# Half-tile signals, a last product in two parts and a store in five parts at the ends of a two-layer decoder trunk

### What is the reference?

```python
x = layer_norm(ALPHA * x + y, ln_g[i, 0], ln_b[i, 0])
f = moe_ffn(x, ...)          # 64 experts of width 256, 8 per token, and a shared one
x = layer_norm(ALPHA * x + f, ln_g[i, 1], ln_b[i, 1])
x = x + sigmoid(x @ ple_gate_w[i]) * (p[i] @ ple_w[i])
```

### Which lines change?

`over_done` is raised after each half of a tile, and the norm waits for its half. The fourth quarter of the gate product is computed in two parts of 256 columns, in both layers; the second of them goes to the bank of the first quarter. The sigmoid and VectorE follow these five parts, and the result is stored in these five parts.

```diff
+PLE_PARTS = [(0, 0, 512), (0, 512, 1024), (1, 0, 512), (1, 512, 768), (1, 768, 1024)]
...
-    USED[PIECE_PLE[_layer] + 4] = ("pg", 4 * (_layer + 1))
+    USED[PIECE_PLE[_layer] + 4] = ("pg", len(PLE_PARTS) * (_layer + 1))
...
-            for t in range(NT):
-                sp.wait_ge(sem("ple_done"), NT * (DEPTH - 1) + t + 1)
-                sp.dma_start(out[0, t * P:(t + 1) * P], x[:, t]).then_inc(sem("stored"), 16)
-            sp.wait_ge(sem("stored"), 16 * NT)
+            parts, rows_done = 0, 0
+            for t, lo, hi in PLE_PARTS:
+                if hi == D:
+                    rows_done += 1
+                    sp.wait_ge(sem("ple_done"), NT * (DEPTH - 1) + rows_done)
+                else:
+                    parts += 1
+                    sp.wait_ge(sem("ple_part"), (len(PLE_PARTS) - NT) * (DEPTH - 1) + parts)
+                sp.dma_start(out[0, t * P:(t + 1) * P, lo:hi], x[:, t, lo:hi]).then_inc(sem("stored"), 16)
+            sp.wait_ge(sem("stored"), 16 * len(PLE_PARTS))
...
-                            last.then_inc(sem("over_done"), 1)
+                                last.then_inc(sem("over_done"), 1)
...
                 def gate_product(q):
-                    t, half = q // 2, q % 2
+                    t, lo, hi = PLE_PARTS[q]
+                    to = acc[:, t, lo:hi]
+                    if q == len(PLE_PARTS) - 1:
+                        to = acc[:, 0, 0:hi - lo]
+                        pe.wait_ge(sem("sig_ready"), len(PLE_PARTS) * layer + 1)
                     for j in range(4):
...
                         for i in range(2):
-                            last = mm(acc[:, t, half * 512:(half + 1) * 512], xT[:, 2 * j + i, t * P:(t + 1) * P],
-                                      w[:, i, half * 512:(half + 1) * 512], start=(j == 0 and i == 0), stop=(j == 3 and i == 1))
+                            last = mm(to, xT[:, 2 * j + i, t * P:(t + 1) * P], w[:, i, lo:hi], start=(j == 0 and i == 0), stop=(j == 3 and i == 1))
                         if j == 3:
                             last.then_inc(sem("pg_full"), 1)
-                        elif q == 3:
+                        elif q == len(PLE_PARTS) - 1:
                             last.then_inc(rows_used, 1)
...
-                for q in range(4):
-                    act.wait_ge(sem("pg_full"), 4 * layer + q + 1)
-                    c = slice((q % 2) * 512, (q % 2 + 1) * 512)
-                    af(sig_o[:, q // 2, c], acc[:, q // 2, c], ACT.Sigmoid).then_inc(sem("sig_ready"), 1)
+                for q, (t, lo, hi) in enumerate(PLE_PARTS):
+                    act.wait_ge(sem("pg_full"), len(PLE_PARTS) * layer + q + 1)
+                    src = acc[:, 0, 0:hi - lo] if q == len(PLE_PARTS) - 1 else acc[:, t, lo:hi]
+                    af(sig_o[:, t, lo:hi], src, ACT.Sigmoid).then_inc(sem("sig_ready"), 1)
...
-                        elif half == 0:
-                            dve.wait_ge(sem("over_done"), NT * layer + t + 1)
+                        else:
+                            dve.wait_ge(sem("over_done"), 2 * NT * layer + 2 * t + half + 1)
...
-                for q in range(4):
-                    t, c = q // 2, slice((q % 2) * 512, (q % 2 + 1) * 512)
-                    ps = wait_full(dve, (layer, ("pw", q)))
-                    dve.wait_ge(sem("sig_ready"), 4 * layer + q + 1)
-                    free(tt(z[:, t, c], sig_o[:, t, c], ps[:, :], ALU.mult), (layer, ("pw", q)))
-                    wait_read(dve, (layer, ("pw", q)))
-                    last = tt(x[:, t, c], x[:, t, c], z[:, t, c], ALU.add)
-                    if q % 2:
+                for q, (t, lo, hi) in enumerate(PLE_PARTS):
+                    bank = (layer, ("pw", 2 * t + lo // 512))
+                    ps = wait_full(dve, bank)
+                    dve.wait_ge(sem("sig_ready"), len(PLE_PARTS) * layer + q + 1)
+                    last = tt(z[:, t, lo:hi], sig_o[:, t, lo:hi], ps[:, lo % 512:lo % 512 + hi - lo], ALU.mult)
+                    if hi % 512 == 0:
+                        free(last, bank)
+                        wait_read(dve, bank)
+                    else:
+                        step(last)
+                    last = tt(x[:, t, lo:hi], x[:, t, lo:hi], z[:, t, lo:hi], ALU.add)
+                    if hi == D:
                         step(last, sem("ple_done"))
+                    else:
+                        last.then_inc(sem("ple_part"), 1)
```

More of the change, by code:

```diff
@@ L1491, in tail @@
                 pe.wait_ge(sem("xT2_read_dve"), layer + 1)
-                gate_product(2)
-                gate_product(3)
+                for q in range(2, len(PLE_PARTS)):
+                    gate_product(q)
             mlstm()
```

### Where does the old version spend its time?

How to read it: one execution, slowest core, us unless ns; L and a number is a source line. 1 busy time by engine, 2 the same in 40 slices (tenths; PEclk the granted TensorE clock), 3 DMA queues, 4 the chain that set the end, 5 groups by cost and what they waited for, 6 DMA issues and landing times.

```text
span 1413.8 us, 26032 instructions
## 1 busy us (share of the span) xinstructions
PE 1318.4 (93%) x10823; PEld 843.3 (60%) x10858; DVE 490.4 (35%) x1294; ACT 249.7 (18%) x497; POOL 40.1 (3%) x78
## 2 busy tenths in 40 slices
PE   7999899999997998998999898999989989989988
PEld 6885655555564555653588675565546555646633
DVE  4344532323222331334223646323333122333233
ACT  2213211111011110111132642211101011111111
POOL 1000000000000000000100130000000000000000
PEclk9999999999999999999999999999999999999999
DMA  9833589999999999999953024799999999999970
GB/s 329 295 120 127 220 355 421 421 421 421 421 409 421 420 420 420 421 420 299 302 170 120 31 68 179 298 388 420 422 421 421 419 420 420 421 420 421 420 313 30
DMA packets 98876, 470.25 MB, mean 333 GB/s; under 512 B 24224, under 2 KB 42864, under 8 KB 45904
## 3 DMA queue, kind: packets, MB, share of 16 engines
q1 hardware_dynamic: 94832, 453.08, 79.8%
q0 software_dynamic: 3936, 15.63, 3.6%
HBM read 467.63 MB, written 1.05 MB: 332 GB/s over the span
## 4 chain that ended last, share of the span: by engine, by line
PE 79%; DMA 14%; DVE 4%; ACT 2%; issue 1%; SPq 0%; POOL 0%; DVEq 0%; ACTq 0%
PE work L1166 20%; PE work L1199 13%; DMA ring<-in_exp_w_down 11%; PE work L1153 10%; PE acc L1217 7%; PE work L819 6%; PE work L828 5%; PE acc L1479 4%; PE acc L854 4%; DMA ring<-in_exp_w_up 1%; PE work L1045 1%; PE work L1127 1%; PE acc L1137 1%; DMA ring<-in_mlstm_w_in 1%; PE work L1172 1%
## 5 line engine op out<-in xcount | busy, mean ns | idle before, releaser
L1166 PE MATMUL work<-ring,z 128*64 128x256 f32 (+1 forms) x4096 | 367.1, 391 | 28.0 <-DMA ring<-in_exp_w_up 27.8
L1166 PEld LDWEIGHTS work<-ring,z 128*64 128x64 f32 (+1 forms) x4096 | 225.4, 128 | 160.8 <-issue 53.2
L1199 PE MATMUL work<-ring,hid 128*64 128x512 f32 (+1 forms) x1024 | 193.2, 637 | 28.8 <-DMA ring<-in_exp_w_down 20.4
L1153 PE MATMUL work<-onehot,bufC 128*128 128x128 bf16 x1664 | 158.2, 226 | 0.0
L1153 PEld LDWEIGHTS work<-onehot,bufC 128*128 128x128 bf16 x1664 | 138.2, 147 | 14.6 <-issue 14.0
L1199 PEld LDWEIGHTS work<-ring,hid 128*64 128x64 f32 (+1 forms) x1024 | 58.3, 132 | 126.5 <-issue 112.8
L1153 PE MATMUL work<-onehot,bufA 128*128 128x128 bf16 x832 | 119.5, 225 | 0.0
L2207 DVE TENSOR_TENSOR silu<-silu,work 128x256 f32<-128x256 f32 x36 | 15.2, 421 | 262.7 <-ACT silu L1667 262.7
L1217 PE MATMUL acc<-bufB,hot_T 128*128 128x512 bf16 x264 | 88.7, 380 | 2.2 <-issue 1.9
L819 PE MATMUL work<-xT,ring 128*128 128x256 f32 x384 | 85.0, 384 | 2.2 <-DMA ring<-in_mlstm_w_in 2.0
L1153 PEld LDWEIGHTS work<-onehot,bufA 128*128 128x128 bf16 x832 | 86.6, 146 | 0.0
(11 more groups left out here) (383 smaller groups left out, 1256.5 us busy)
## 6 DMA issues: line engine op xcount, KB each, us to landing
ring<-in_exp_w_gate SPq DMA_DIRECT2D x130, 1024.0 KB, 17.5
ring<-in_exp_w_up SPq DMA_DIRECT2D x130, 1024.0 KB, 19.5
ring<-in_exp_w_down SPq DMA_DIRECT2D x130, 1024.0 KB, 19.3
ring<-in_mlstm_w_in SPq DMA_DIRECT2D x12, 1024.0 KB, 12.5
ring<-in_ple_gate_w SPq DMA_DIRECT2D x8, 1024.0 KB, 16.2
ring<-in_nsa_w_in SPq DMA_DIRECT2D x6, 1024.0 KB, 7.9
ring<-in_mlstm_w_out SPq DMA_DIRECT2D x4, 1024.0 KB, 12.2
ring<-in_nsa_w_in SPq DMA_DIRECT2D x16, 256.0 KB, 5.2
```

Of the source, the lines that this page charges most:

```text
L1153: ins = mm(dst, x_part[s][:, t, k::KD], onehot[:, hot, t, 0:n_slots], start=(s == 0 and t == 0), stop=(s == 2 and t == NT - 1))
L1166: last = mm(ps[slots, col:col + FF], xg[:, k, slots], wk, start=(k == 0), stop=(k == KD - 1))
L1199: ins = mm(banks[half][b * size:(b + 1) * size, :], turned[:, c:c + size], wk, start=(k == 0), stop=(k == 1))
```

### What were the times without the change?

| what | value |
|---|---|
| median of 3 runs | 1415.52 us (1414.24 to 1419.42) |
| the profiled execution: its time, and its span | 1415.57 us, 1413.8 us |
| busy share of the span: TensorE matmul, VectorE, ScalarE | 93%, 35%, 18% |
| granted TensorE clock in the 40 slices | 0.9 or more in each |
| DMA in the expert loop, in the last slice | 421 GB/s, 30 GB/s |
| VectorE product 128x256 f32 (L2207), ScalarE activation 128x256 f32 (L1667) | 421 ns, 385 ns |
| VectorE step 128x512 f32 at the end (L2359, L2361) | 0.69 us |
| layer 0's gate product (L1479) starts; layer 1's | 663.6 us; 1380.0 us |

### Did it help?

Change in run time: -0.27%.

| what | before | after |
|---|---|---|
| median, 17 runs each, interleaved | 1414.83 us (1411.28 to 1419.42) | 1410.15 us (1408.89 to 1416.56) |
| ratio after to before, 95% interval | | 0.9973 (0.9963 to 0.9983) |
| the profiled execution: its time, its span | 1415.57, 1413.8 us | 1409.25, 1407.4 us |

The ratio stands for 3.8 us less, with 2.4 to 5.2 us as its interval; the two medians are 4.7 us apart, inside it. The two profiled executions are 6.4 us apart, which is more than that. The question for the traces is which part of the 6.4 us belongs to the change.

The account below looks back on a forecast made before the run. TensorE and expert loads bound most of a layer, one dependent chain its end. Earlier signal 1.3, layer 1's split 0.55 and stores 0.8 sum to 2.65 us: 1415.5 to about 1412.8 us, range 1410.0 to 1416.4.

Parts of the forecast that it names:

- One dependent chain, with the loads over: At a layer's end, expert loads are over and one chain remains, from the last expert scatter to the store.
- The norm starts after the first half's sum: Layer norm on VectorE starts 0.7 us earlier at each layer's end; 0.65 us gained per layer, together 1.3 us.
- The last quarter in two parts adds 0.2 us in each layer: Gate product's last quarter: two parts of 16 matmuls at 0.221 us need 7.1 us instead of 6.9 us.
- Shorter steps behind it: After the last gate matmuls, sigmoid 0.61 to near 0.39 us, both VectorE steps 0.69 to 0.42: 0.75 us less.
- Layer 0's split comes out even: In layer 0 only the sigmoid lies on the path into the next mixer, so the split gains nothing there.
- The smaller last store: At the program's end the last store is 128 KB, not 512 KB: 0.9 us by load rate, 0.8 us counted.
- The way to slower: Weight loads not hidden behind narrower matmuls: each layer's end grows 6.9 us, about 1427 us; slower by over 0.5%: 0.03.

Follow-up runs that it names:

- the six kernels: The kernel before (1414.83 us), the changed one (1410.15), half signals alone (1412.84), without half signals (1412.91), stores by quarters alone (1413.68), stores as before (1412.07).

### Why was the prediction right, and by how much its terms were off?

The forecast was 2.65 us less, a time of 1412.8 us with 1410.0 to 1416.4 as the range. Measured were 1410.15 us and a ratio of 0.9973 (0.9963 to 0.9983), which is 3.8 us less (2.4 to 5.2). The time stands only 0.15 us inside the range. The forecast started from 1415.5 us, the median of three runs; from the 1414.83 us of all 17 its sum would give 1412.2 us.

The main cause of the outcome is that the change shortens one dependent chain at the ends of the two layers, in which each engine waits for the one before it. The stages that it touches became 3.05 us shorter in the traces: 1.33 us by the earlier signal, 0.73 us by the split last quarter, 0.99 us by the smaller last store.

- *One dependent chain, with the loads over.* The chain is right for both layers, the loads only for layer 1: the last slice of the program moved 30 GB/s, but the two slices that hold layer 0's end moved 299 and 302 GB/s, for the next layer. Nothing in layer 0's chain waited for them.
- *The norm starts after the first half's sum.* Forecast 0.65 us in each layer, 1.3 us in all. VectorE's wait fell from 2.73 to 2.06 us, and the gate product started 0.66 and 0.67 us sooner. With this signal alone the kernel took 2.4 us less (0.6 to 4.1), and with it taken back the changed kernel's gain fell from 3.8 to 2.5 us. The forecast took the 0.66 us for which TensorE was idle before layer 1's transposes as what could be gained. The size came out, but that idle time was not the bound: it was 1.08 us in layer 0 of the same execution, and in the changed kernel 0.41 us of it are left in both layers. What was gained is the 0.67 us by which the signal came earlier. A wait that is shortened gives at most what the next engine was idle, and that varied: with the signal alone layer 1's transposes started at 1377.85, just as TensorE's other products ended, while VectorE had been done since 1377.77; in layer 0 TensorE still waited 0.41 us.
- *The last quarter in two parts adds 0.2 us in each layer.* This is the term that was mis-sized: it measured 0.04 us in layer 1 and 0.02 us in layer 0 (20.64 for 20.62 us). The step of 0.221 us for a 256-column matmul came from a group whose first 128 matmuls ran at a granted clock of 0.94 (29.50 us; in the profile after, 27.89 us at 1.00). At the full clock 256 of the same kind take 55.49 us, 0.217 us each. By that price the two parts add 32 x 0.217 - 20.62/3 = 0.07 us (an estimate). During the gate products of both layers the granted clock was 1.00, so the price had to come from such a stretch.
- *Shorter steps behind it: 0.75 us.* Measured 0.75 us: the sigmoid 0.61 to 0.39 us, VectorE's steps 0.70 and 0.69 to 0.43 and 0.42 us. Halving the columns saves less than half. The Trainium skill, page "VectorE: DVE Perf Modes", section "The TRN2 errata — SBUF-src ops pay a fixed extra latency per instruction", gives (N + 151)/0.96 ns for a float32 sum and found it exact at N = 512 and 2048. That is 691 ns at 512 and, as an estimate, 424 ns at 256; the trace agrees, with 0.69 and 0.42 us for the two sums.
- *Layer 0's split comes out even, as 0.2 us added and 0.2 us saved by the shorter sigmoid.* It came out even (from the gate product to the next mixer's projections 36.42 us, now 36.40), but by luck: neither term was there. The split added 0.02 us. The sigmoid, shorter by 0.22 us, left the chain, and ScalarE's copies behind it then waited for TensorE's transposes (0.46 us) and took 1.08 us instead of 0.98 us. From the last gate matmul to the products that follow these copies it was 1.73 us and is 1.70 us.
- *The smaller last store: 0.8 us.* It measured 0.99 us. The span ended 3.07 us after VectorE's last step before, 2.4 us with a last store of 256 KB, 2.08 us with 128 KB, and again 3.05 us in the changed kernel with its stores put back. The store itself landed after 2.6, 2.0 and 1.7 us. The 0.9 us that the load rate gives was the better number than the 0.8 us that was counted. The rows of each store shrink with it (4, 2 and 1 KB per partition); no run here parts the two. By the Trainium skill, page "DMA: Bandwidth & Descriptors", section "Anatomy of one DMA — SWDGE (gpsimd) path", a transfer takes about 2.0 us plus its bytes at 436 GB/s, fitted on GpSimd's queue. The slope agrees (0.90 us for 384 KB); on SyncE's queue the fixed part is smaller here: 1.7 us for all of a 128 KB store leaves about 1.4 us (an estimate with that page's rate). The measurement decides.
- *The way to slower.* If the weight loads did not hide behind narrower matmuls, each layer would grow by 6.9 us. The split's measured 0.04 us rules this out.
- *Where the sum and the time differ.* The stages give 3.05 us, the ratio 3.8 us with 2.4 to 5.2, the medians 4.7 us. No run here resolves the rest. A single pair of profiles misleads more: their spans differ by 6.4 us, of which 3.98 us lie ahead of layer 0's end, in code that did not change. There the executions of before and after differ by where the granted clock falls (0.94 and 0.87 against 1.00 in two stretches that account for 3.3 us, and 0.60 against 0.68 in a third that accounts for 0.6 us). In the traces of the six kernels layer 0's embedding products start anywhere between 647.45 and 651.43 us. That start is later by 3.98 us in before than in after, by 1.8 us in the changed kernel with its old stores, whose code up to there is the same as the changed kernel's on the computing engines, and by 3.9 us in the kernel with the signal alone, which has the full gain of its own stage. So this offset doesn't follow the change.

### What carries over to other kernels?

At the end of a program or of a layer, where one chain is left, the worth of an edit can be summed stage by stage from the trace to some hundredths of a microsecond: signal after the smallest unit that the consumer reads, let the last unit be small, and store it by itself. Stop where the next engine has no idle time left: in the changed kernel 0.41 us are left in each layer before the transposes, so a still earlier signal might gain up to that (an estimate; it was not tried). Take a narrow instruction's price from a stretch at the same clock. Where two steps meet, ask which engine bounds the next one once the first is shorter. When a change is worth 0.2% and runs scatter by 0.3%, compare the stages between fixed marks in the two traces, not the spans.

### What did the runs show of the hardware?

- A float32 product with 128 x 128 weights, in two parts of 256 columns, costs hardly more TensorE time than in one of 512: 32 records of 512 columns and 32 of 256 took 20.66 us, against 20.62 us for 48 of 512. The weight loads of 0.19 us hide behind steps of about 0.22 us, with little room left; narrower parts than this were not tried.
- A store's time to landing on SyncE's queue was 1.7, 2.0 and 2.6 us for 128, 256 and 512 KB: about 1.4 us and the bytes at the load rate (an estimate from these three).
- The granted clock fell in other places from one execution to the next, under the same code. One of these falls came with TensorE busy for all of the 7.00 us before it. This moved a trace's span by some microseconds, more than the whole change.
